# A hybrid mixer and expert decoder: the token mixers in another order, on new PSUM banks

## What was changed

The stream of weights changes: in layer 0 shift and scale of the first half width, s0, q0, then the second half width, s1, q1; in layer 1 s0, s1, q0, q1; then k, v and u in both, with the other modulation pieces between them. The mean, the norm and the gain of s are worked out while q and k are projected. The scores (block 1 first) get their causal mask as a third product in PSUM, and maximum and exponential read PSUM; the query's own forget bias, a constant along each row of the softmax, is left out. v is projected behind the scores, u0 behind the transposes of the probabilities, u1 behind the products with v. The attention branch is normalised and transposed first, and the output projection takes its two pieces (h = 0) before the gating branch is transposed. The forget loads are issued at the start, and the first scaling of x is ScalarE's. Copies of v, the forget sums and the spatial weights move from VectorE to ScalarE.

```diff
         for key in chunks:
             stream.extend(key + (h,) for h in range(2))
 
-    put(*ada(0, "shift_mix", "scale_mix"))
-    mixer_ada = (dict(zip("qkvu", ada(0, "gate_mix", "shift_ffn"))), dict(zip("qkvu", ada(1, "gate_ffn", "scale_ffn"))))
+    mixer_ada = (ada(0, "gate_mix", "shift_ffn"), ada(1, "gate_ffn", "scale_ffn"))
     out_ada = ada(0, "scale_ffn")
     dense_ada = ada(0, "gate_ffn") + ada(1, "shift_mix", "scale_mix", "gate_mix", "shift_ffn")
     assert len(dense_ada) == 2 * (SD - 1)
+    OUT_ORDER = ((0, 0), (1, 0), (0, 1), (1, 1))
+
+    def take(layer, *pieces):
+
+        stream.extend(("in", layer, p[0], int(p[1])) for p in pieces)
+
     for layer in range(DEPTH):
-        for name in ("q", "k", "v", "u", "s"):
-            put(("in", layer, name))
-            if name in mixer_ada[layer]:
-                put(mixer_ada[layer][name])
+        if layer == 0:
+            for half in range(2):
+                put(*(ada(0, kind)[half] for kind in ("shift_mix", "scale_mix")))
+                take(0, *(("s0", "q0"), ("s1", "q1"))[half])
+        else:
+            take(1, "s0", "s1", "q0", "q1")
+        take(layer, "k0", "k1")
+        put(mixer_ada[layer][0])
+        take(layer, "v0")
+        put(mixer_ada[layer][1])
+        take(layer, "v1", "u0")
+        put(mixer_ada[layer][2])
+        take(layer, "u1")
+        put(mixer_ada[layer][3])
         if layer == 0:
             put(out_ada[0])
-        for half in range(2):
-            for h in range(2):
-                stream.append(("out", layer, half, h))
-                if (layer, half, h) == (0, 0, 1):
-                    put(out_ada[1])
+        for half, h in OUT_ORDER:
+            stream.append(("out", layer, half, h))
+            if layer == 0 and h != half:
+                stream.append(out_ada[1] + (1 - half,))
...
-            return (4 if n < MIX_DONE else 2) + n % 2
+            for chunks in mixer_ada:
+                if key in chunks:
+                    return (7, 7, 3, 5)[chunks.index(key)]
+            if key in out_ada:
+                return 2 + out_ada.index(key)
+            return (4, 5, 6, 7)[n]
+
+        MIX_T = (2, 3, 4, 5)
+        S_FIRST, Q_FIRST, K_FIRST, V_FIRST, U_FIRST, PV_FIRST, SGU_FIRST = 4, 0, 2, 6, 6, 0, 4
+        Y_MIX = (0, 6)
+        BLOCK_ORDER = (1, 0)
...
             act.activation(c_act[:, :], vec[:, 0, 0:KC], ACT.Silu).then_inc(c_ready, 1)
+            act.wait_ge(seed_zero, 1)
+            load_seed(0)
+            load_seed(1)
+            load_forget(0)
...
+                    for i in range(NT):
+                        act.wait_ge(rstd_ready, i + 1)
+                        act.activation(xn[:, i, :], x_sb[:, i, :], ACT.Copy, scale=rstd[:, NORM_MIX, i:i + 1]).then_inc(xn_ready, 1)
+                    for half in range(2):
+                        advance(("in", 0, "s", half))
+                        act.wait_ge(ada_done, 2 * (half + 1))
+                        input_parts(0, modulation(0, 0), (xT_ready, 0), parts=range(2 * half, 2 * half + 2))
+                        if half == 0:
+                            load_spatial(0)
+                            advance(("in", 0, "q", 0))
...
-                    advance(*ada(0, "scale_mix")[0], 0)
+                    advance(*ada(0, "scale_mix")[0], 1)
+                    for half in range(2):
+                        advance("in", 0, "s", half)
+                        finish(2 * (half + 1))
+                        dve.wait_ge(ada_done, 2 * (half + 1))
+                        input_parts(0, modulation(0, 0), (xT_ready, 0), parts=range(2 * half, 2 * half + 2))
...
+                for n, qb in enumerate(BLOCK_ORDER):
+                    src = bank(0 if qb else S_FIRST, 4 if qb else 2)
+                    dve.wait_ge(score_ps, 2 * L + n + 1)
+                    V.tensor_reduce(nmax[:, qb, :], src.rearrange("p (h k) -> p h k", h=H), AX_X, ALU.max, negate=True).then_inc(max_ready, 1)
+                    if n == 0:
+                        finish(numbers[1] + 1)
+                        advance("in", L, "u", 0)
+                advance(*chunks[2], 1)
+                dve.wait_ge(exp_ready, 2 * L + 2)
+                link(V.reciprocal(rsums[:, :, :], psums[:, :, :]))
+                advance("in", L, "u", 1)
...
+                entry = lambda kc: 4 * (3 * L) + kc // 2 + 1
+                project("s", S_FIRST, 0, entry)
+                if L == 0:
+                    heads("q", Q_FIRST, 0)
                     for _ in range(2):
                         ada_reduce()
...
+                project("s", S_FIRST, 1, entry)
+                if L == 1:
+                    heads("q", Q_FIRST, 0)
+                heads("q", Q_FIRST, 1)
...
                     for h in range(H):
+                        at0 = h * nk
+                        mm(dst[:, at0:at0 + nk], qz[:, h, qb * P:(qb + 1) * P], kT[:, h // 2, 0:nk], start=True, stop=False, skip_group_check=True)
+                        mm(dst[:, at0:at0 + nk], neg_pick[:, h, :], LT[:, 0:nk], start=False, stop=False, skip_group_check=True)
+                        l = mm(dst[:, at0 + nk - P:at0 + nk], ident_b[:, :], future_b[:, :], start=False, stop=True, skip_group_check=True)
                     l.then_inc(score_ps, 1)
...
+                project("v", V_FIRST, 0)
+                project("v", V_FIRST, 1)
 
                 pe.wait_ge(exp_ready, 2 * L + 2)
                 for b in range(24):
...
+                pe.wait_ge(v_ready, 2 * (L + 1))
+                project("u", U_FIRST, 0)
...
+                project("u", U_FIRST, 1)
...
+                pe.wait_ge(attn_ready, 2 * (L + 1))
+                branch_transposed(0, attn)
+                pe.wait_ge(s_ready, 2 * L + NT)
+                for g in range(G):
+                    dst = bank(SGU_FIRST + 2 * g // G)[:, (g % (G // 2)) * NT * DH:(g % (G // 2) + 1) * NT * DH]
+                    l = mm(dst.rearrange("p (i d) -> p i d", i=NT), wT[:, g, :], s_sb[:, :, g * DH:(g + 1) * DH], start=True, stop=True)
+                l.then_inc(mix_ps, 1)
+
+                pe.wait_ge(gelu_ready, 4 * L + 4)
+                for half, h in OUT_ORDER:
+                    if (half, h) == (0, 1):
+                        pe.wait_ge(sgu_ready, 2 * (L + 1))
+                        branch_transposed(1, sgu)
+                    moving_weights(("out", L, half, h), lambda b: bank(Y_MIX[b] + half), NT, (lambda kc: 4 * (3 * L + 1) + kc // 2 + 1) if half == 0 else None)
```

More of the change, by code:

```diff
@@ L561, in input_squares, with input_parts @@
                     sq(i, layer * NR + (NORM_FFN if ffn else NORM_MIX))
-            def input_parts(n, scale_bias, ps_ready, first=0, split=True):
-                for b in range(4):
+            def input_parts(n, scale_bias, ps_ready, banks=(0, 1, 2, 3), split=True, parts=range(4)):
+                for b in parts:
                     if b in ACT_BANKS:
@@ L632, in _ @@
                     act.dma_start(w_r[:, :, :], w_router[0].rearrange("(k p) e -> p k e", p=P)).then_inc(router_landed, 16)
+                else:
+                    advance(("in", 1, "s", 1))
+                    act.wait_ge(ada_done, DENSE_DONE)
+                    input_parts(3, modulation(1, 0), (xT_ready, 8))
+                advance(("in", L, "q", 1))
+                products_done(act, ("in", L, "s", 1))
+                for i in range(NT):
+                    act.activation(s_sb[:, i, :], bank(S_FIRST + i), ACT.Gelu_apprx_tanh, accum_out=ssum[:, i:i + 1]).then_inc(gelu_ready, 1)
+                advance(("in", L, "k", 0))
+                act.wait_ge(mean_ready, L + 1)
+                sq = squares(lambda i: (s_sb[:, i, :], nmean[:, i:i + 1]))
+                for i in range(NT):
+                    sq(i, L * NR + SV)
+                advance(("in", L, "k", 1))
                 act.wait_ge(zeros, L + 1)
@@ L648, in _ @@
                 act.activation(fz[:, 3, :], fz[:, 3, :], ACT.Ln, bias=1.0).then_inc(lnz_ready, 1)
-                advance(("in", L, "s", 1))
-                for qb, S in enumerate((S0, S1)):
-                    act.wait_ge(max_ready, 2 * L + qb + 1)
+                for n in range(2):
+                    act.wait_ge(wT_ps, 2 * L + n + 1)
+                    act.activation(wT[:, 4 * n:4 * n + 4, :], bank(S_FIRST + n).rearrange("p (a t) -> p a t", t=P), ACT.Copy).then_inc(wT_ready, 1)
+                products_done(act, ("in", L, "k", 1))
@@ L653, in _ @@
                     for h in range(H):
-                        a = act.activation(S[:, h, :], S[:, h, :], ACT.Exp, bias=nmax[:, qb, h:h + 1], accum_out=psums[:, qb, h:h + 1])
+                        a = act.activation(S[:, h, :], src[:, h * nk:(h + 1) * nk], ACT.Exp, bias=nmax[:, qb, h:h + 1], accum_out=psums[:, qb, h:h + 1])
                     a.then_inc(exp_ready, 1)
+                products_done(act, ("in", L, "v", 1))
+                for i in range(NT):
+                    act.activation(v_sb[:, i, :], bank(V_FIRST + i), ACT.Copy).then_inc(v_ready, 1)
@@ new lines, in _ @@
```

(182 more changed lines are left out.)

201 lines of the change are left out of this document (59 added, 142 removed).

## What the kernel has to compute

```python
def token_mixer(h, ...):
    z = jnp.einsum('bsd,dc->bsc', h, w_in)            # q, k, v, forget, u, s columns
    ...
    log_f = jax.nn.log_sigmoid(z[..., o3:o4] + b_forget)
    attn = forgetting_attention(q, k, v, log_f)       # causal, bias L_q - L_k, L = cumsum(log_f)
    uv = jax.nn.gelu(z[..., o4:])
    u = uv[..., :SGU_WIDTH]
    sv = layernorm_nobias(uv[..., SGU_WIDTH:], g_v)
    sgu = spatial_gating(u, sv, w_spatial, b_spatial) # u * (tril(w) @ sv + b), 128 positions a chunk
    merged = jnp.concatenate([rmsnorm(attn, g_out_attn), rmsnorm(sgu, g_out_sgu)], axis=-1)
    return jnp.einsum('bsm,md->bsd', merged, w_out)

for l in range(2):
    mod = silu(c) @ w_ada[l] + b_ada[l]               # six vectors of 1024
    h = rmsnorm(x, g_pre_mix[l]) * (1.0 + sc_m) + sh_m
    x = x + (1.0 + gt_m) * rmsnorm(token_mixer(h, ...), g_post_mix[l])
    h = rmsnorm(x, g_pre_ffn[l]) * (1.0 + sc_f) + sh_f
    y = swiglu(h, ...) if l == 0 else moe_swiglu(h, ...)
    x = x + (1.0 + gt_f) * rmsnorm(y, g_post_ffn[l])
```

## Where the time went without the edit

| | |
|---|---|
| time, median of three | 1547.97 us |
| profiled execution | 1548.11 us, span 1546.3 us |
| TensorE / VectorE / ScalarE busy | 1444.1 / 1276.5 / 938.1 us (93% / 83% / 61%) |
| chain that ended last | PE 87%, DVE 7%, issue 2% |
| one modulation operation on VectorE (L883) | 760 ns, x168 |
| one `w_lo` write (L388) / `w_hi` write (L382) | 2280 / 1907 ns, x399 |
| TensorE busy from 600 us to the end | 930.47 of 946.00 us |
| TensorE busy, 120 to 140 us / 140 to 160 us | 16.67 / 15.26 us |

### Its profile

One profiled execution on the slowest core, in us unless ns is written; L12 is line 12 of the kernel. 1 busy time (PEld: TensorE's weight loads), 2 busy tenths in 40 slices (PEclk: granted clock), 3 DMA queues, 4 the chain that ended last, 5 costly groups with the idle time before them and its releaser, 6 DMA issues.

```text
span 1546.3 us, 17114 instructions
## 1 busy us (share of the span) xinstructions
PE 1444.1 (93%) x6921; PEld 1210.1 (78%) x6921; DVE 1276.5 (83%) x993; ACT 938.1 (61%) x764; POOL 34.0 (2%) x46
## 2 busy tenths in 40 slices
PE   3797789999798799999999999999999999999995
PEld 2786668888787688888888888888888888888884
DVE  7777787784777579898989889989989889889985
ACT  1336434333435457777777777777777777777773
POOL 1000000000100100000000000000000000000000
PEclk9998999999899889999999999999999999999998
DMA  9963687877463359999999999999999999999991
GB/s 356 303 240 131 225 301 266 301 266 253 150 220 134 109 189 367 369 367 361 380 342 362 366 370 364 368 361 340 367 369 366 370 378 325 359 381 359 371 378 69
DMA packets 211798, 473.79 MB, mean 306 GB/s; under 512 B 10832, under 2 KB 15096, under 8 KB 211712
## 3 DMA queue, kind: packets, MB, share of 16 engines
q1 hardware_dynamic: 205344, 468.83, 84.1%
q10 hardware_dynamic: 6368, 3.79, 0.9%
HBM read 471.54 MB, written 1.05 MB: 306 GB/s over the span
## 4 chain that ended last, share of the span: by engine, by line
PE 87%; DVE 7%; issue 2%; DMA 1%; ACT 1%; ACTq 1%; POOL 1%; SPq 0%; POOLq 0%; DVEq 0%
PE ps L1321 26%; PE ps L1323 26%; PE ps L1322 26%; DVE ada_acc L883 3%; PE ps L1366 2%; DVE w_lo L388 1%; DMA raw<-in_w_in_dram 1%; PE ps L1468 1%; PE ps L1569 1%; PE ps L1299 1%; POOL rstd L821 1%; PE ps L1570 1%; PE ps L1555 1%; ACTq L518 0%; PE ps L1556 0%
## 5 line engine op out<-in xcount | busy, mean ns | idle before, releaser
L388 DVE TENSOR_TENSOR w_lo<-raw,w_hi 128x2048 fp32r<-128x2048 f32 (+1 forms) x399 | 906.8, 2280 | 117.9 <-ACT w_hi L382 114.7
L382 ACT ACTIVATE w_hi<-raw 128x2048 fp32r<-128x2048 f32 (+1 forms) x399 | 760.0, 1907 | 276.6 <-PE ps L1323 234.6
L1321 PE MATMUL ps<-w_hi,hT_hi 128*128 128x512 f32 (+1 forms) x1248 | 489.8, 392 | 10.8 <-DVE hT_lo L956 5.0
L1322 PE MATMUL ps<-w_lo,hT_hi 128*128 128x512 f32 (+1 forms) x1248 | 484.8, 388 | 0.0
L1323 PE MATMUL ps<-w_hi,hT_lo 128*128 128x512 f32 (+1 forms) x1248 | 484.7, 388 | 0.0
L1321 PEld LDWEIGHTS ps<-w_hi,hT_hi 128*128 128x128 f32 x1248 | 235.9, 189 | 63.5 <-issue 13.4
L1323 PEld LDWEIGHTS ps<-w_hi,hT_lo 128*128 128x128 f32 x1248 | 235.9, 189 | 48.7
L1322 PEld LDWEIGHTS ps<-w_lo,hT_hi 128*128 128x128 f32 x1248 | 236.1, 189 | 47.7 <-issue 0.7
L1321 PE MATMUL ps<-w_hi,actT_hi 128*128 128x512 f32 x536 | 214.1, 399 | 1.5 <-DVE actT_lo L977 1.5
L1323 PE MATMUL ps<-w_hi,actT_lo 128*128 128x512 f32 x536 | 209.4, 391 | 0.0
L1322 PE MATMUL ps<-w_lo,actT_hi 128*128 128x512 f32 x536 | 208.6, 389 | 0.0
(11 more groups left out here) (189 smaller groups left out, 862.9 us busy)
## 6 DMA issues: line engine op xcount, KB each, us to landing
raw<-in_w_gate_up_exp_dram SPq DMA_DIRECT2D x224, 1024.0 KB, 7.4
raw<-in_w_down_exp_dram SPq DMA_DIRECT2D x112, 1024.0 KB, 7.2
raw<-in_w_ada_dram SPq DMA_DIRECT2D x48, 1024.0 KB, 6.5
raw<-in_w_in_dram SPq DMA_DIRECT2D x20, 1024.0 KB, 5.4
raw<-in_w_gate_up_dense_dram SPq DMA_DIRECT2D x20, 1024.0 KB, 6.6
raw<-in_w_down_dense_dram SPq DMA_DIRECT2D x11, 1024.0 KB, 5.0
raw<-in_w_out_dram SPq DMA_DIRECT2D x8, 1024.0 KB, 5.2
raw<-in_w_gate_up_dense_dram SPq DMA_DIRECT2D x4, 512.0 KB, 4.5
```

The source lines that it names most:

```text
L382: act.activation(shaped(w_hi, m % STAGED, key), shaped(raw, slot, key), ACT.Copy).then_inc(hi_ready, 1)
L388: nc.vector.tensor_tensor(shaped(w_lo, m % STAGED, key), shaped(raw, n % RAW, key), shaped(w_hi, m % STAGED, key).bitcast(F32), ALU.subtra ...
L1321: mm(dst, s_hi, m_hi, start=start, stop=False, skip_group_check=True)
L1322: mm(dst, s_hi, m_lo, start=False, stop=False, skip_group_check=True)
```

## A guess before measuring

Bounds: VectorE's modulation sums beside weight transfers and ScalarE's forget loads before the first product, then TensorE, broken at each mixer's end. Terms 9 + 12 + 6 + 5 - 3 = 29 us gave 1519 us, range 1507 to 1533.

## Timing with the edit

Change in run time: -0.57%.

The changed kernel takes 1537.83 us where the kernel before takes 1547.35 us: ratio 0.9943, 95% interval 0.9928 to 0.9958, about 9 us faster. Forecast were 29. Its executions lie between 1535.46 and 1544.48 us, and the longer ones have the lower mean clock (0.966 at 1542.4 us of span, 0.977 at 1533.3). The profiled execution is the fastest, 1535.46 us; its span of 1533.3 us is 13.0 us under that of the profile before.

The account below looks back on a forecast made before the run.

Parts of the forecast that it names:

- only about 3 us of transposes stay: Ends of both mixers: early gating norm and half the output projection first leave this of about 9 us serial chain.
- The start: Start of layer 0: half widths bring 12 us of products forward, TensorE resumes near 50 us, 9 us gained.
- products begin after four sums: Start of layer 0: half widths let the first products begin at about 30 us, before VectorE's other four sums.
- The serial chain at the mixers' ends: Gating part, norms and next weight piece in series, about 9 us: 6 us a layer gained, 12 in all.
- The clock behind the gap: Stretch behind the mixers' ends, at granted clock 0.74: without the gap 3 us a layer back, 6 in all.
- The wait for modulation sums ahead of the probabilities: Layer 0: with score copies and masks off VectorE, the wait for its sums gives about 5 us.
- The masks: Scores of both layers: the mask products cost 1.5 us a layer, 3 in all.
- The danger named: Both layers: VectorE's modulation sums between new steps hold up weight pieces, time about 1556 us; chance of slower 0.03.
- The experts behind: Expert part behind the mixers, TensorE over 98% busy: should only start earlier.

## Looking back

### Why the prediction was wrong

Faster was right, 29 us was not: measured are 9 (1547.35 to 1537.83 us). The step that failed is "only about 3 us of transposes stay" at the ends of the mixers: it left no room for new waits, and the largest part of what is missing is one such wait in layer 0. The change hid the gating part behind other products, but VectorE works its program in order, and that program put the sums of a modulation chunk (6.0 us) and a `w_lo` write (2.3 us) between the transposes of the attention branch and the output projection. TensorE idled 6.84 us there and then ran 14 products at half clock, about 2.7 us more. With the fourth modulation chunk summed ahead of the second u piece, where VectorE had idled for 6.5 us, and the next chunk in the place it left, that wait fell to 0.80 us and the kernel took 1529.95 us against 1538.99, 9.0 us less by the medians and 6.6 by the fastest executions.

- **The start: 9 us forecast, 8.1 measured at the first score, but by luck.** The step that products begin after four sums, so that 12 us of them run early, came true (first product at 28.6 us, forecast about 30; the next at 50.7, forecast near 50). Its worth did not: with all eight modulation pieces first, as in the kernel before, the first product came at 39.5 us and the first score only 0.7 us later than with half widths, 1538.80 us in all against 1538.99. Half widths added an idle stretch (TensorE waits 3.07 and 3.52 us for the second half), a second run of products 0.43 us apart and no less work for VectorE. Nearly all of the 8.1 us came from what the forecast did not price: the first product comes at 39.5 us where it came at 46.9, with the forget loads out of ScalarE's way and the scaling of x off VectorE. The loads moved alone, in the kernel before, brought the first product to 43.4 us and no measurable time.
- **The serial chain at the mixers' ends: 12 us forecast, nothing gained.** The price was right: TensorE's idle time there was 3.7 + 0.9 + 1.7 = 6.3 us in layer 0 and 3.7 + 1.7 = 5.4 in layer 1, 11.7 in all. But new waits came in its place, 9.1 us in layer 0 (6.8, 2.0 and 0.3) and 4.7 in layer 1 (2.5, 2.0 and 0.2), 13.8 in all. The 2.0 us in each stand between the gating transposes and the second half of the output projection; with two groups of transposes the way from a transpose to `hT_lo` is walked twice. With the sums moved 5.8 us of waits are left.
- **The clock behind the gap: 6 us forecast, about 3 measured.** In layer 0 it gave nothing back, since the new wait is as long as the old: 14 products at half clock took 5.95 us, before 5.99. In layer 1 the clock of 500 to 520 us went from 0.78 to full, and TensorE's busy time between first score and next norm fell by 1.4 us although the masks added 1.8. The Trainium skill, "TensorE: Matmul & The Clock Gate", Part 1, says that half rate is the gate's resting state and that work releases it. The products behind the new wait, 0.43 us apart and then 0.23, agree.
- **The wait for modulation sums ahead of the probabilities: 5 us forecast.** Only 1.8 us of it were there, and they are gone. The chain of waits runs through VectorE's sums from 93 to 127 us, but TensorE was busy nearly all that time and waited 0.89 us for modulation and 0.88 us for the probabilities. A chain names one path of several equally tight ones; the idle time of the bounding engine is the price.
- **The masks: 3 us forecast.** Right in size: a head's scores went from 0.87 to 0.98 us apart in the larger block, 0.9 us for eight heads, and the smaller block is alike: 1.8 us a layer. Layer 1 up to its scores and the dense part between the layers changed by 0.3 and 0.1 us.
- **The danger named.** "VectorE, with modulation sums between the new steps, holds up each piece of weights" was the right mechanism. I priced it as an all-or-nothing case at 1556 us and left it out of the likeliest sum, where a part of it belonged.
- **The experts behind: no change forecast.** The profile shows 2.8 us from the last mixer to the end, 1.5 of them in the routing, where the clock of a stretch differs between the kernels' profiles. The fastest of nine executions was profiled, so the profiles differ by 13.0 us and the medians by 9.5.

With the sums moved the gain is 18 us (ratio 0.9884). What is missing to 29 lies mostly in the 5.8 us of waits still left at the mixers' ends, in the 3.2 us of the wait for sums that weren't there, and in the clock.

### What to carry to other kernels

Price the hiding of a serial chain by the idle time of the engine that bounds the kernel, not by the length of the chain: at the mixers' ends this gave 11.7 us, and for the chain of 34 us through VectorE's sums 1.8. Then walk the program of every other engine through the new order, for what stands there in front of the step that is now urgent: a piece of background work belongs where that engine would have waited. An earlier first product is worth only what is still ahead at the next point where all engines meet.

### What the runs showed of the hardware

- The granted clock also falls under a busy TensorE, and not in each execution. In the mixers it did so in the same work each time, some 2 to 3 us into the 48 products of the probabilities with v, in three of the twelve passes that the six profiles have. The first line below is the changed kernel; then come the changed kernel with the sums moved, the same with all eight modulation pieces of layer 0 first, and the kernel before with its forget loads early:

```profile
475.94 5.55 PE L1515 MATMUL ps<-scratch 128*128 128x64 f32 x48
467.84 8.04 PE L1516 MATMUL ps<-scratch 128*128 128x64 f32 x48
476.22 8.02 PE L1505 MATMUL ps<-scratch 128*128 128x64 f32 x48
129.93 8.15 PE L1468 MATMUL ps<-scratch 128*128 128x64 f32 x48 [0.87 <-DVE scratch L1064]
```

- With the sums moved, TensorE was busy for 30 us without a gap at full clock and then ran at 0.65 and 0.50 at 469 to 479 us. With all modulation pieces first it had 0.50 at 479 to 489 us, busy before and through it. The changed kernel had full clock in both stretches. By the Trainium skill ("TensorE: Matmul & The Clock Gate", Part 1) activity releases the gate; by that alone the clock would have stayed full here, and the measurement decides. Why the same products fell in three profiles and not in the others is open. It also means that a stage of one profile is good to a few us only, and its length is to be read beside its clock.
- A load of 4 KB took 7.49 us to issue from ScalarE's queue when five others had just been issued from it, and 0.60 to 0.79 us when issued early. It held ScalarE's next computation (8.4 us of idle before the first input part).
- The mean clock and the span go together over the executions of the changed kernel: 0.977 and 1533.3 us, 0.966 and 1542.4 us.
